# A new order of the work of one head in the HGRN mixer of a fused two-block kernel

### What does this kernel compute?

```
def hgrn2_mixer(h, lb, w_in, o_norm, w_o):
    ...
    f = lb + (1.0 - lb) * jax.nn.sigmoid(f_x.astype(jnp.float32))
    q = heads(jax.nn.silu(q_x.astype(jnp.float32)), DK)
    k = heads(1.0 - f, DK)
    log_f = heads(jnp.log(f), DK)
    v = heads(i_x, DV)
    b = jnp.cumsum(log_f, axis=3)
    b_ref = b[:, :, :, C // 2:C // 2 + 1, :]
    b_last = b[:, :, :, -1:, :]
    q_rel = q * jnp.exp(b - b_ref)
    k_rel = k * jnp.exp(b_ref - b)
    a = jnp.where(causal, jnp.einsum('bhncd,bhnsd->bhncs', q_rel, k_rel), 0.0)
    o_intra = jnp.einsum('bhncs,bhnse->bhnce', a, v)
    q_dec = q * jnp.exp(b)
    k_dec = k * jnp.exp(b_last - b)
    chunk_decay = jnp.exp(b_last[:, :, :, 0, :])
    def step(state, xs):
        qd, kd, vc, dec = xs
        o_inter = jnp.einsum('bhcd,bhde->bhce', qd, state)
        state = dec[..., None] * state + jnp.einsum('bhcd,bhce->bhde', kd, vc)
        return state, o_inter
    ...
    o = rms_norm(o, o_norm) * gate
    return o.reshape(B, S, HV).astype(h.dtype) @ w_o
```

### Which lines change?

The order of work in the three queues of this stage changes; no arithmetic does. On TensorE `turn_out(i - 1)` goes ahead of the pairs; in the first head the spread of the norm goes inside projection 0, and five steps of projection 2 go ahead of the pairs, the states behind its last step; in the last head the steps of `hgrn_o` are laid out anew. On ACT the first front's roundings move. On VectorE y and its gate move from behind the mask to the end of the body before, the split of y moves from inside `front` to behind the chain of states (in the last head ahead of it), and the remainder of the third block moves from inside `front` to ahead of it (behind it in the first front).

```diff
--- before.py
+++ after.py
@@ -1708,20 +1708,22 @@
 
     readers = [("hg_qf", 2), ("hg_qf", 2), ("hg_v", 1), ("hg_gx", 1)]
 
-    def project(j, i, ahead, between={}):
+    def project(j, i, ahead, between={}, ks=range(BLK)):
 
         b = FIRST["hgrn_heads"] + 4 * ahead + j
-        pe.wait_ge(M.sem("blocks_split"), i * 4 + (splits_before(b) + 1))
-        if j < 2 and isinstance(i, int) and i == 0:
-            pe.wait_ge(M.sem("hg_raw"), j + 1)
-        else:
-            reader, per = readers[j]
-            pe.wait_ge(M.sem(reader), i * per + per)
-        for k in range(BLK):
+        if ks[0] == 0:
+            pe.wait_ge(M.sem("blocks_split"), i * 4 + (splits_before(b) + 1))
+            if j < 2 and isinstance(i, int) and i == 0:
+                pe.wait_ge(M.sem("hg_raw"), j + 1)
+            else:
+                reader, per = readers[j]
+                pe.wait_ge(M.sem(reader), i * per + per)
+        for k in ks:
             if k in between:
                 between[k]()
             mm = split_matmul(pe, M, M.bank(j), b, k, M.a_hi[:, k, :], M.a_lo[:, k, :], k == 0, k == 7)
-        mm.then_inc(used, 1)
+        if ks[-1] == BLK - 1:
+            mm.then_inc(used, 1)
 
     def turn_values(i, ahead):
 
@@ -1740,11 +1742,11 @@
                     mm = pe.matmul(M.bank(STATE_BANK[r])[:, s], R.kt[rows, s], R.v[rows, s], start=True, stop=True)
         mm.then_inc(M.sem("hg_chunk_states"), 1)
 
-    def turn_out(i, bank=OUT_T_BANK):
+    def turn_out(i):
         pe.wait_ge(M.sem("hg_scaled"), i + 1)
         for t in range(QT):
             s = slice(t * P, (t + 1) * P)
-            mm = pe.transpose(M.bank(bank)[:, s], R.ot[:, s], M.t("ident", P))
+            mm = pe.transpose(M.bank(OUT_T_BANK)[:, s], R.ot[:, s], M.t("ident", P))
         mm.then_inc(M.sem("hg_out_turned"), 1)
 
     def out(i):
@@ -1767,14 +1769,20 @@
     part = lambda u, ks: part_of_tile_pe(pe, M, "hgrn_o", u, R.y_hi, R.y_lo, ks)
 
     def head(i, nxt, prev):
-        if nxt:
+        if nxt and prev:
             project(0, i, 1)
             project(1, i, 1)
+            turn_out(i - 1)
+        elif nxt:
+            project(0, i, 1, {1: spread})
+            project(1, i, 1)
+            project(2, i, 1, ks=range(0, 5))
         else:
             pe.wait_ge(M.sem("hg_qf"), 16)
-            pe.wait_ge(M.sem("hg_y_split"), 5)
-            part(0, range(0, 5))
-            part(1, range(0, 3))
+            pe.wait_ge(M.sem("hg_y_split"), 6)
+            part(0, range(0, 6))
+            part(1, range(0, 4))
+            turn_out(i - 1)
         pe.wait_ge(M.sem("hg_rel"), i + 1)
         for t in range(QT):
             s = slice(t * P, (t + 1) * P)
@@ -1785,32 +1793,31 @@
             s = slice(t * P, (t + 1) * P)
             mm = pe.transpose(M.bank(KEY_BANK)[:, s], R.k_dec[:, s], M.t("ident", P))
         mm.then_inc(M.sem("hg_keys_turned"), 1)
-        if nxt and prev:
-            turn_out(i - 1)
-
         def added_states():
             pe.wait_ge(M.sem("hg_v"), i + 1)
             pe.wait_ge(M.sem("hg_keys_kept"), i + 1)
             pe.wait_ge(M.sem("hg_pairs_masked"), i + 1)
             if prev:
 
-                pe.wait_ge(M.sem("hg_y"), i if nxt else i - 1)
+                pe.wait_ge(M.sem("hg_y"), i)
             states()
 
+        if nxt and prev:
+            project(2, i, 1, {5: added_states})
+        elif nxt:
+            project(2, i, 1, ks=range(5, 8))
+            added_states()
         if nxt:
-            project(2, i, 1, {5: added_states})
             project(3, i, 1)
             turn_values(i, 1)
         else:
-            pe.wait_ge(M.sem("hg_y_split"), 6)
-            part(0, range(5, 6))
-            part(1, range(3, 4))
-            added_states()
             part(1, range(4, 6))
             part(2, range(0, 3))
-            pe.wait_ge(M.sem("hg_gx"), 8)
-            turn_out(i - 1, 3)
+            added_states()
             part(2, range(3, 6))
+            pe.wait_ge(M.sem("hg_y_split"), 7)
+            for u in range(3):
+                part(u, range(6, 7))
         out(i)
 
     def spread():
@@ -1820,18 +1827,13 @@
 
     open_halves_pe(pe, M, "norm_2", "hgrn_heads", 4, M.a_lo, branch_last)
     turn_values(0, 0)
-    spread()
     head(0, True, False)
     with pe.Fori(1, MLA_H - 1) as i:
         head(i, True, True)
     head(7, False, True)
-    pe.wait_ge(M.sem("hg_y_split"), 7)
-    for u in range(3):
-        part(u, range(6, 7))
-    pe.wait_ge(M.sem("hg_y"), 7)
-    part(3, range(0, 2))
+    pe.wait_ge(M.sem("hg_gx"), 8)
+    part(3, range(0, 7))
     turn_out(7)
-    part(3, range(2, 7))
     pe.wait_ge(M.sem("hg_y_split"), 8)
     for u in range(4):
         part(u, range(7, 8))
@@ -1870,20 +1872,17 @@
         act.wait_ge(M.sem("hg_gx"), i + (ahead + 1))
         act.activation(R.sg, R.gx, ACT.Sigmoid).then_inc(M.sem("hg_sig"), 1)
         if not ahead:
-            round_next(i, 0, 2)
+            values(i, 0)
         act.wait_ge(M.sem("hg_f"), i + (ahead + 1))
         act.activation(R.logf, R.f, ACT.Ln).then_inc(M.sem("hg_logf"), 1)
-        if ahead:
-            round_next(i, 1, 3)
-        else:
-            values(i, 0)
+        if not ahead:
+            round_next(i, 0, 2)
+        round_next(i, ahead, 3)
         act.wait_ge(M.sem("hg_diffs"), i + (ahead + 1))
         act.activation(R.e_ref, R.d_ref, ACT.Exp).then_inc(M.sem("hg_exp"), 1)
         act.activation(R.e_neg, R.d_ref, ACT.Exp, scale=-1.0).then_inc(M.sem("hg_exp"), 1)
         act.activation(R.e_last, R.d_last, ACT.Exp).then_inc(M.sem("hg_exp"), 1)
         act.activation(R.e_b, R.b, ACT.Exp).then_inc(M.sem("hg_exp"), 1)
-        if not ahead:
-            round_next(i, 0, 3)
 
     def body(i, nxt):
         act.wait_ge(M.sem("hg_keys_turned"), i + 1)
@@ -1948,11 +1947,9 @@
         dve.wait_ge(M.sem("blocks_used"), i * 4 + (FIRST["hgrn_heads"] + 4 * ahead + 2))
         dve.tensor_tensor(R.f, M.bank(1), R.scale, ALU.mult).then_inc(M.sem("hg_qf"), 1)
 
-    def front(i, ahead, finished=False):
+    def front(i, ahead):
         dve.wait_ge(M.sem("blocks_used"), i * 4 + (FIRST["hgrn_heads"] + 4 * (ahead + 1)))
         dve.tensor_tensor(R.gx, M.bank(3), R.scale, ALU.mult).then_inc(M.sem("hg_gx"), 1)
-        if not ahead:
-            rest_next(i, 0, 1)
         dve.wait_ge(M.sem("hg_sig"), i * 3 + (3 * ahead + 1))
         dve.tensor_scalar(R.f, R.f, column(R.one_lb, i, ahead), column(R.lb, i, ahead), ALU.mult, ALU.add)
         dve.drain().then_inc(M.sem("hg_f"), 1)
@@ -1960,7 +1957,6 @@
         dve.wait_ge(M.sem("hg_sig"), i * 3 + (3 * ahead + 2))
         dve.tensor_tensor(R.sq, R.sq, R.qx, ALU.mult)
         dve.drain()
-        rest_next(i, ahead, 2)
         dve.wait_ge(M.sem("hg_logf"), i + (ahead + 1))
         dve.tensor_tensor_scan(R.b, M.t("restart32", T), R.logf, 0.0, ALU.mult, ALU.add)
         dve.drain()
@@ -1968,8 +1964,6 @@
         dve.tensor_tensor(chunks(R.d_ref), b, b[:, :, 16:17].broadcast_to([P, N_CH, CH]), ALU.subtract)
         dve.tensor_tensor(chunks(R.d_last), b[:, :, 31:32].broadcast_to([P, N_CH, CH]), b, ALU.subtract)
         dve.drain().then_inc(M.sem("hg_diffs"), 1)
-        if finished:
-            split_y(i - 1)
         dve.wait_ge(M.sem("hg_exp"), i * 4 + (4 * ahead + 2))
         dve.tensor_tensor(R.q_rel, R.sq, R.e_ref, ALU.mult)
         dve.tensor_tensor(R.k_rel, R.k, R.e_neg, ALU.mult)
@@ -1977,6 +1971,8 @@
         dve.wait_ge(M.sem("hg_exp"), i * 4 + (4 * ahead + 4))
         dve.tensor_tensor(R.k_dec, R.k, R.e_last, ALU.mult)
         dve.drain().then_inc(M.sem("hg_dec"), 1)
+        if not ahead:
+            rest_next(i, 0, 2)
         rest_next(i, ahead, 3)
         if ahead:
             dve.wait_ge(M.sem("hg_out"), i + ahead)
@@ -1986,12 +1982,6 @@
     def gated(i, ahead):
         dve.wait_ge(M.sem("hg_sig"), i * 3 + (3 * ahead + 3))
         dve.tensor_tensor(R.gate, R.sg, R.gx, ALU.mult)
-        dve.drain()
-
-    def y(i, bank=OUT_T_BANK):
-        dve.wait_ge(M.sem("hg_out_turned"), i + 1)
-        dve.scalar_tensor_tensor(out=R.norm, in0=R.gate, scalar=M.c("o_norm"), in1=M.bank(bank),
-                                 op0=ALU.mult, op1=ALU.mult).then_inc(M.sem("hg_y"), 1)
         dve.drain()
 
     def split_y(i):
@@ -2003,11 +1993,10 @@
         dve.copy_predicated(R.masked.rearrange("p (a b) -> p a b", a=QT), mask,
                             M.bank(PAIR_BANK).rearrange("p (a b) -> p a b", a=QT))
         dve.drain().then_inc(M.sem("hg_pairs_masked"), 1)
-        if prev and nxt:
-            y(i - 1)
-            gated(i, 0)
         if nxt:
             rest_next(i, 1, 0)
+        if prev and not nxt:
+            split_y(i - 1)
 
         for t in range(QT):
             if nxt and t == 2:
@@ -2024,18 +2013,22 @@
                                          in1=added, op0=ALU.mult, op1=ALU.add)
                 dve.drain()
             dve.nop().then_inc(M.sem("hg_chained"), 1)
+        if prev and nxt:
+            split_y(i - 1)
```

(17 more changed lines are left out.)

### What did one profiled run look like?

The page is one execution under the profiler, slowest core; times in us unless marked ns, Lnnn a source line. Parts: engine busy times, 40 slices in busy tenths (PEclk is TensorE's granted clock), DMA queues, the critical chain, the costliest instruction groups (busy, mean ns, idle before and its releaser), DMA issues.

```text
span 2822.3 us, 38838 instructions
## 1 busy us (share of the span) xinstructions
PE 2685.0 (95%) x13937; PEld 2153.7 (76%) x13937; DVE 1627.2 (58%) x3039; ACT 1142.3 (40%) x1982; POOL 117.6 (4%) x104
## 2 busy tenths in 40 slices
PE   7999999999999999998999998999999989999998
PEld 5567888887887888886866875677777768788887
DVE  6335825557786725545854267755677775563451
ACT  4444322236774322224355317832455552322221
POOL 0000000000000000000320010000011110000000
PEclk9999999999999999998999989999999999999999
DMA  4112333322222333321211310022222212423331
GB/s 142 45 60 60 112 98 96 98 74 76 78 77 68 97 100 94 99 88 45 75 46 31 105 45 2 1 75 82 83 68 68 75 53 90 134 90 100 94 99 65
DMA packets 59684, 217.82 MB, mean 77 GB/s; under 512 B 6432, under 2 KB 6560, under 8 KB 59424
## 3 DMA queue, kind: packets, MB, share of 16 engines
q1 hardware_dynamic: 57920, 209.76, 24.3%
q0 software_dynamic: 1632, 6.29, 0.6%
HBM read 211.83 MB, written 4.19 MB: 77 GB/s over the span
## 4 chain that ended last, share of the span: by engine, by line
PE 79%; DVE 11%; ACT 3%; DVEq 3%; issue 3%; ACTq 0%; DMA 0%; POOL 0%; SPq 0%
PE ps L379 23%; PE ps L380 22%; PE ps L381 22%; DVE work L2328 1%; PE ps L520 1%; DVE ring_lo L319 1%; DVE big L3487 1%; DVEq L3545 1%; PE ps L771 1%; DVE work L2347 1%; PE ps L2253 1%; PE ps L2489 1%; ACT ring_hi L312 1%; PE ps L2082 1%; PE ps L581 1%
## 5 line engine op out<-in xcount | busy, mean ns | idle before, releaser
L379 PE MATMUL ps<-a_hi,ring_hi 128*128 128x512 f32 (+1 forms) x1960 | 775.6, 396 | 39.2 <-DVE ring_lo L319 23.8
L381 PE MATMUL ps<-a_hi,ring_lo 128*128 128x512 f32 (+1 forms) x1976 | 765.7, 387 | 0.0
L380 PE MATMUL ps<-a_lo,ring_hi 128*128 128x512 f32 (+1 forms) x1896 | 735.0, 388 | 0.0
L319 DVE TENSOR_TENSOR ring_lo<-ring,ring_hi 128x1024 fp32r<-128x1024 f32 x358 | 438.1, 1225 | 503.5 <-ACT ring_hi L312 474.4
L312 ACT ACTIVATE ring_hi<-ring 128x1024 fp32r<-128x1024 f32 x376 | 395.7, 1055 | 500.0 <-PE ps L381 499.5
L379 PEld LDWEIGHTS ps<-a_hi,ring_hi 128*128 128x128 f32 x1960 | 373.1, 190 | 124.9 <-DVE ring_lo L319 17.9
L381 PEld LDWEIGHTS ps<-a_hi,ring_lo 128*128 128x128 f32 x1976 | 376.0, 190 | 76.0
L380 PEld LDWEIGHTS ps<-a_lo,ring_hi 128*128 128x128 f32 x1896 | 360.7, 190 | 70.2 <-issue 1.2
L380 PE MATMUL ps<-hid_lo,ring_hi 128*128 128x512 f32 (+1 forms) x992 | 380.3, 383 | 0.0
L379 PE MATMUL ps<-hid_hi,ring_hi 128*128 128x512 f32 (+1 forms) x928 | 354.6, 382 | 0.0
L381 PE MATMUL ps<-hid_hi,ring_lo 128*128 128x512 f32 (+1 forms) x928 | 354.2, 382 | 0.0
(11 more groups left out here) (444 smaller groups left out, 3231.2 us busy)
## 6 DMA issues: line engine op xcount, KB each, us to landing
ring<-weights SPq DMA_DIRECT2D x392, 512.0 KB, 3.6
h<-x SPq DMA_DIRECT2D x1, 2048.0 KB, 9.2
residual<-h POOLq DMA_DIRECT2D x4, 512.0 KB, 3.4
h<-residual POOLq DMA_DIRECT2D x1, 2048.0 KB, 11.0
out<-h POOLq DMA_DIRECT2D x1, 2048.0 KB, 7.9
tab<-tables SPq DMA_DIRECT2D x1, 1648.0 KB, 15.5
big<-positions SPq DMA_DIRECT2D x1, 256.0 KB, 3.8
col<-columns SPq DMA_DIRECT2D x1, 164.5 KB, 4.0
```

Source lines behind the costliest of these rows:

```text
L319: dve.tensor_tensor(lo, M.ring[:, b % RING, :], hi.bitcast(F32), ALU.subtract).then_inc(M.sem("blocks_split"), 1)
L379: pe.matmul(out, w_hi, hi, start=start, stop=False)
L380: pe.matmul(out, w_hi, lo, start=False, stop=False)
L381: return pe.matmul(out, w_lo, hi, start=False, stop=stop)
```

### How long did it take before?

| | |
|---|---|
| median of three runs | 2824.09 us (2822.04 to 2826.06) |
| the profiled execution, its time and its span | 2824.09 us, 2822.3 us |
| PE, DVE, ACT busy share of the span | 95%, 58%, 40% |
| mean granted TensorE clock | 0.984 |
| remainder of one block, L319 DVE (x358) | mean 1225 ns |
| rounding of one block, L312 ACT (x376) | mean 1055 ns |
| HGRN heads in the span | about 645 to 871 us |

### What was predicted before the run?

The prediction took TensorE to set the HGRN stage's pace, with VectorE's chain ending just in time. Added waits of 12 (middle heads), 5 (first) and 5 us (last) gave 22 us on 2824.1: 2846 us, range 2835 to 2855.

### Did it help?

The edit cost 1.2% of the run time.

| | before | after |
|---|---|---|
| median | 2824.89 us (2822.04 to 2826.06, 4 runs) | 2859.05 us (2857.44 to 2862.2, 4 runs) |
| ratio | | 1.0124 (95% interval 1.0106 to 1.0141) |
| span of the profiled execution | 2822.3 us | 2859.0 us |
| PE busy | 2685.0 us | 2700.4 us |
| mean granted TensorE clock | 0.984 | 0.978 |

The change made the kernel slower by 34 us. 22 us were forecast, and the time lies above the range.

The account below looks back on a forecast made before the run.

Parts of the forecast that it names:

- What bounds the stage: HGRN stage of eight heads: TensorE sets the pace at about 27.4 us a head, almost without a gap.
- The middle heads: Six heads: earlier transpose meets output about 2.1 us later; TensorE waits about 2.2 us each, the first 1.2; sum 12 us.
- The first head: Third projection waits about 6 us instead of 1.08 for its remainder, made behind the decayed keys; 5 us net.
- The last head: TensorE waits 6 us for the scaling; 0.97, 2.05 and about 1 us behind are saved; 5 us net.
- the sum: Whole HGRN stage: waits of middle, first and last heads add as 12 + 5 + 5 = 22 us on 2824.1.
- The strongest case for the other side: VectorE's two operations absorbed in ACT/VectorE gaps, transpose never late, first and last heads' gaps close: 2820 us; faster given 0.06.

### Why was the prediction right in its waits and wrong in its size?

The main cause of the 34 us, 33.3 of them in the HGRN stage: the new order makes TensorE, which paced this stage, wait 21.2 us more than before, and behind six of the nine waits that are longer than 2 us its granted clock falls to half for some microseconds, which lengthens its work by 10.1 us. About 2 us more lie at the edges of the waits. With the waits filled with unused products, which end when the waits did, the clock was 1.00 throughout and the stage was 8.6 us shorter.

- **What bounds the stage.** I said that TensorE sets the pace at 27.4 us a head with nearly no gap, so a new order can hardly gain and easily lose. Right: a middle head was 27.41 us with PE busy all of it. One reading in that step was off: I said that only the waits before the pairs of the first and last head exceed a microsecond, but the one before the last head's pairs was 0.97 us, and the longest was 2.05 us, ahead of that head's chunk states.
- **The middle heads.** I said that two shifts add up: the transpose of the scaled output is asked for earlier, and VectorE delivers it about 2.1 us later, since the split of y and a remainder lie ahead of the front instead of in its waits on ScalarE. Forecast 12 us of waits in six heads; measured 13.3. The first of the six was forecast at 1.2 us and waited 2.01; with the first head put back it waited 0.60, so the late first head passes 1.4 us on to it. Counted from the transposed values of the same head, the scaling ended at 13.81 us before (823.83 less 810.02) and at 15.77 us after (818.83 less 803.06), 2.0 us later. With the transpose alone put back behind the keys the wait was 0.95 us and a head took 28.6 us; with VectorE's order alone put back, 0.32 us and 28.0 us; with both changes 2.26 us and 30.9 us on average. So the slack pays for each change alone to a good part, but only once: alone they cost 1.2 and 0.6 us a head, together 3.5 us, of which about 1.0 us is the lower clock. Which of VectorE's two operations costs how much was not measured.
- **The first head.** I said that the third projection would wait about 6 us for a remainder made behind the decayed keys, 5 us net. The wait was 5.12 us, and with 0.34 us behind it, less the 1.08 and 0.68 us of before, 3.7 us net. With the whole first head put back the stage shortened by 7.2 us: about 3.8 us of these waits, 1.4 us of the wait of the head behind it, and some 2 us of clock (the work behind the wait took 16.59 us, and 14.64 us with the wait filled and the clock at 1.00).
- **The last head.** Forecast 6 us of wait and 5 us net; the wait was 5.97 us and the net of all waits there 4.2 us. That these two are close is luck: by the step's own terms, 6 less the saved 0.97, 2.05 and about 1 us, the net is 2 us and not 5. The wait of 2.05 us did go, but nothing was saved behind: two waits of 1.17 and 2.15 us stand where 0.63 and 1.44 us stood. With the last head put back the stage shortened by 5.6 us, 3.6 of them waits. What I had not seen: part of this wait can only move. With VectorE's front put back instead, the split of the sixth y came late and TensorE waited 5.25 us for it at the start of the last head.
- **The step that failed is the sum**, "12 + 5 + 5 = 22 us". It took each wait at its own length and put the work behind the waits at its old speed. The waits were indeed 21.2 us more, but that work was slower: the granted clock was 0.87 over the first head, 0.95 over three of the middle heads, 0.89 and 0.92 over the two stretches of the last, where it had been 1.00 before. TensorE's work took 1.95 us more behind the wait of the first head, 4.9 us more behind three waits of the middle heads, 1.55 and 1.66 us more behind two waits of the last: 10.1 us, for which the sum had nothing. The 2 us at the edges of the waits were missing too.
- **Where the term could have been read.** The waits that the kernel before had in this stage, of at most 2.05 us, left the clock at 1.00. But outside the stage, and behind its first 20 us, its trace has twelve waits of 2.2 to 6.6 us, and within 2 us of the end of nine of them the granted clock was at 0.50. Two of them, of the lengths that were forecast (timeline, then the stretches behind them):

```profile
1301.78 0.77 PE L379 MATMUL ps<-a_hi,ring_hi 128*128 128x512 f32 x1 [4.78 <-DVE ring_lo L319]
...
1901.38 0.79 PE L379 MATMUL ps<-a_hi,ring_hi 128*128 128x512 f32 x1 [2.27 <-DVE ring_lo L319]
```

```profile
1302.00:1307.00 5.00, 5.00 (x12) 3.88 (x13) 1.20 (x1) 0.00 (x0) 0.00 (x0) 0.50 0.72 202
...
1902.00:1904.00 2.00, 2.00 (x6) 1.61 (x5) 1.88 (x2) 0.00 (x0) 0.00 (x0) 0.50 0.73 184
```

The Trainium skill, page "TensorE: Matmul & The Clock Gate", section "Terms", puts the penalty of a lowered clock at the time spent in it times the share of the clock that is missing. In the middle heads the trace agrees: 1.7 us by the granted clock, 1.6 us by the lengths of the two kinds of head. In the first head it does not: 0.13 of 27.12 us is 3.5 us, and the work took 1.95 us longer. The granted clock was 0.50 there from 662 us to 664 us already, and TensorE stood still until 664.13, so part of the low clock fell on no work. The section "Part 1: The HAM clock gate" says that the low level is the default which activity lifts. The run with filled waits agrees for this kernel: 1.00 throughout, 8.6 us less.

The strongest case for the other side, VectorE's two operations absorbed between it and ScalarE, did not occur. Where the two operations had stood in the front, VectorE now sat idle for 1.04 and 1.25 us, waiting for ScalarE, and ahead of the front it had no gap of that size to take them in:

```profile
809.33 1.22 DVE L1961 TENSOR_TENSOR_SCAN big<-tab,big 128x512 f32<-128x512 f32 x1 [1.04 <-ACT big L1877]
...
813.18 0.69 DVE L1968 TENSOR_TENSOR big<-big 128x512 f32<-128x512 f32 x1 [1.25 <-ACT big L1883]
```

### What carries over to other kernels?

When TensorE paces a stage without a gap, look for each product's operand at how late it lands behind the moment TensorE asks for it, and count slack once: two moves that each nearly fit into it do not fit together. Work of another engine that fills a wait inside a dependent chain is free there and costs most of its length in front of the chain (here 2.0 us of delay for two operations of 2.4 us). And a forecast of new TensorE waits of the lengths seen here, 2.2 to 6 us, needs a second term, the products behind the wait at half the clock; here it was 10.1 us on top of 21.2 us of waits. What the trace at hand shows behind its own waits of such lengths, anywhere in the kernel, is the first place to look for it.

### What did the runs show of the hardware that I had not expected?

- Waits of TensorE of nearly the same length either cost clock or not. In the middle heads of the changed kernel the clock fell behind waits of 2.26, 2.27 and 2.27 us and did not behind 2.01, 2.24 and 2.24 us; with the first head put back it fell behind waits of 2.29, 2.28 and 2.28 us and stayed full behind another of 2.28 us. In the last head it fell behind 2.15 us, and with VectorE's front put back it did not behind 2.16 us. Behind waits of at most 1.2 us it stayed at 1.00 over the middle heads.
- Each fall in a middle head cost 1.6 us of about 30 us. Behind the waits of 5.12 and 5.97 us the clock was low for longer, but the fall cost only 1.95 and 1.55 us, as it had begun while TensorE still waited.
- Giving the clock back returns a little less than it had cost: 10.1 us of slower work, 8.6 us of stage, since a wait of 1.4 us that the slow work had hidden is back.
